# The combination of the experts' rows inside the next mixer block and inside the final block

## The chip, the cores and the metric

One core of one Trainium2 chip. The metric is device time in microseconds of one execution. TensorE (PE) multiplies, VectorE (DVE), ScalarE (ACT) and GpSimd (POOL) do the elementwise work, SyncE (SP) issues loads and stores.

## The reference

Two layers of a decoder trunk over 1024 tokens of width 1024 in float32. Each layer is a mixer (gated linear attention, chunked gMLP and a short convolution, on columns of one projection) and a mixture of 32 experts of which each token uses two.

```python
for l in range(DEPTH):
    h = rms_norm(x, attn_norm[l])
    proj = h @ w_in[l]
    ...
    x = x + mixed @ w_out[l]
    h = rms_norm(x, ffn_norm[l]).reshape(B * S, D)
    y = hier_moe(h, ...)        # two experts' rows per token, weighted and summed
    x = x + y.reshape(B, S, D)
return rms_norm(x, final_norm)
```

## The kernel before, in words

X stays in SBUF as eight tiles of 128 tokens x 1024. The program is a row of blocks with a barrier after each (`phase`, L112): setup, then for each layer `mixer`, `route`, `experts` and `combine`, and at last `final`.

- Setup loads the eight tiles of X (L161), makes constants on GpSimd (L177 to L198) and takes the squares' sum of each tile on ScalarE (L135). VectorE turns the eight sums into means (L139), GpSimd takes their power -1/2 (L143).
- A mixer works on halves of four tiles. Of half 0, ScalarE norms tile 0 (L597) and VectorE tiles 1 to 3 (L714). TensorE transposes them, bank by bank (L411), ScalarE reads each bank into hT_hi (L601), and VectorE makes the rest hT_lo (L719). Every product of float32 is three matmuls of parts hi and lo.
- The weights come in chunks of 128 rows (groups gk_u, qk, v, g, vg, conv0, conv1, out0, out1, eight chunks each). SyncE loads a chunk into one of four raw buffers (L351) once GpSimd has split the one that was there; ScalarE makes w_hi (L593), GpSimd w_lo (L378), both in rings of five; TensorE multiplies (L574). The orders of ScalarE and of TensorE are written out by hand: `high_to` says up to which chunk w_hi is made at each point, and `between` in which chunk a step of the attention is put.
- The gate chain of a half: gate logits on TensorE (L438) ahead of chunk qk3, bias on VectorE (L733), exp and ln on ScalarE (L628, L629), a scan on VectorE (L742).
- `experts` writes the experts' output rows to `y_rows` in DRAM, first experts' rows first. `combine` (L1592) loads for each tile both experts' rows, all from SyncE (L1610), through four buffers; VectorE adds them with the tokens' weights to X, two `scalar_tensor_tensor` per tile (L1628); ScalarE takes the squares (L135); then mean and power for all eight tiles. It also zeroes the mixer's state on GpSimd (L147, L148).
- `final` loads the gain (L1648), multiplies each tile by its reciprocal root and the gain (L1659) and stores it (L1652).

## Time and profile before

| | us |
|---|---|
| median of 3 runs | 1676.28 (1675.49 to 1676.36) |
| the profiled execution's own time | 1674.63 |
| its span | 1672.9 |
| busy: PE / DVE / ACT / POOL | 1475.1 / 1017.8 / 879.4 / 608.8 |
| mean granted TensorE clock | 0.952 |

The span is what the profiler saw from the first to the last instruction. Busy times are sums over stages with different limits; what a stage waits for is read from its timeline. Matmuls overlap and their ends are modelled, so their starts are the numbers to go by.

### The profile page before, as it was taken

What the parts mean: (1) busy time and instruction counts of PE and PEld (TensorE: products, weight loads), DVE (VectorE), ACT (ScalarE), POOL (GpSimd) and SP (SyncE); (2) the same over time, 40 slices, a digit from 0 to 9 for tenths busy, and PEclk for the clock granted to TensorE, in tenths of its full rate; (3) what the DMA queues carried; (4) which work ended last, traced back from release to release, by engine and by line L of the source; (5) the groups of instructions that cost most, each with busy time, mean ns of one, the idle gap of its engine ahead of it and who ended that gap; (6) DMA issues with size and microseconds to landing.
All of it is one profiled execution on the core that took longest, in us unless ns stands there. A gap on an engine that the chain in (4) does not pass through costs nothing. (4 is left out here: it accounts for less than half of the span.)

```text
span 1672.9 us, 23386 instructions
## 1 busy us (share of the span) xinstructions
PE 1475.1 (88%) x7558; PEld 1184.7 (71%) x7558; DVE 1017.8 (61%) x1451; ACT 879.4 (53%) x1391; POOL 608.8 (36%) x470
## 2 busy tenths in 40 slices
PE   5999999999569999999199999999993999999960
PEld 5778788778258877777087778878761788777750
DVE  1225322261879999998532362214438899999966
ACT  6423344232458788777354333523332788777842
POOL 4526445263222322222045354535423233322310
PEclk9999999999879999999699999999996999999985
DMA  5313233231579999996543232322334999999947
GB/s 181 90 48 91 82 96 89 53 87 57 193 268 348 376 378 366 360 361 266 212 112 86 54 87 79 101 67 69 104 98 174 342 363 362 367 368 376 367 153 284
DMA packets 139761, 335.31 MB, mean 200 GB/s; under 512 B 28176, under 2 KB 61232, under 8 KB 131504
## 3 DMA queue, kind: packets, MB, share of 16 engines
q1 hardware_dynamic: 120688, 300.86, 52.1%
q0 software_dynamic: 19008, 33.60, 5.4%
q8 instruction: 40, 0.66, 0.1%
q14 instruction: 25, 0.20, 0.0%
HBM read 323.88 MB, written 46.14 MB: 221 GB/s over the span
## 5 line engine op out<-in xcount | busy, mean ns | idle before, releaser
L378 POOL TENSOR_TENSOR w_lo<-w_raw,w_hi 128x512 fp32r<-128x512 f32 (+3 forms) x288 | 347.0, 1220 | 407.5 <-ACT w_hi L593 407.5
L1484 DVE TENSOR_TENSOR gu_lo<-R_gu,gu_hi 128x1024 fp32r<-128x1024 f32 x256 | 298.8, 1218 | 23.7 <-ACT gu_hi L1422 23.6
L1422 ACT ACTIVATE gu_hi<-R_gu 128x1024 fp32r<-128x1024 f32 x256 | 253.6, 1054 | 87.6 <-DMA R_gu<-in_w_up_dram 51.9
L593 ACT ACTIVATE w_hi<-w_raw 128x512 fp32r<-128x512 f32 (+3 forms) x288 | 156.2, 559 | 204.0 <-PE bank L574 188.7
L1553 PE MATMUL bank<-gu_hi,xT_hi 128*128 128x512 f32 x512 | 207.9, 406 | 12.4 <-DVE xT_lo L1490 12.4
L1355 POOL DMA_INDIRECT XB<-h_rows,idx_in x68 | 108.2, 1591 | 291.0 <-PE bank L1543 264.2
L1555 PE MATMUL bank<-gu_hi,xT_lo 128*128 128x512 f32 x512 | 201.6, 394 | 0.0
L1554 PE MATMUL bank<-gu_lo,xT_hi 128*128 128x512 f32 x512 | 201.0, 393 | 0.0
L574 PE MATMUL bank<-w_hi,hT_hi 128*128 128x512 f32 (+2 forms) x512 | 178.5, 349 | 0.0
L574 PE MATMUL bank<-w_lo,hT_hi 128*128 128x512 f32 (+2 forms) x512 | 172.9, 338 | 0.0
L574 PE MATMUL bank<-w_hi,hT_lo 128*128 128x512 f32 (+2 forms) x512 | 172.9, 338 | 0.0
L1380 POOL DMA_INDIRECT y_rows<-YB,idx_out x64 | 90.1, 1408 | 191.9 <-DVE YB L1531 187.8
L1484 DVE TENSOR_TENSOR dn_lo<-R_dn,dn_hi 128x1024 fp32r<-128x1024 f32 x128 | 151.5, 1225 | 8.0 <-ACT dn_hi L1422 7.8
L1422 ACT ACTIVATE dn_hi<-R_dn 128x1024 fp32r<-128x1024 f32 x128 | 128.4, 1058 | 0.0
L574 PE MATMUL bank<-hT_hi,w_hi 128*128 128x512 f32 x320 | 128.3, 401 | 0.0
L1553 PEld LDWEIGHTS bank<-gu_hi,xT_hi 128*128 128x128 f32 x512 | 97.0, 189 | 40.7 <-issue 18.5
L574 PE MATMUL bank<-hT_hi,w_lo 128*128 128x512 f32 x320 | 125.0, 391 | 0.0
L574 PE MATMUL bank<-hT_lo,w_hi 128*128 128x512 f32 x320 | 124.7, 390 | 0.0
L1555 PEld LDWEIGHTS bank<-gu_hi,xT_lo 128*128 128x128 f32 x512 | 96.9, 189 | 21.1
L1582 PE MATMUL bank<-dn_hi,hbT_hi 128*128 128x512 f32 x256 | 105.7, 413 | 6.1 <-DVE dn_lo L1484 6.1
L773 DVE COPY_PREDICATED PT<-causal,bank 128x256 f32<-128x256 int32 x32 | 12.7, 447 | 161.4 <-PE bank L459 161.4
L1554 PEld LDWEIGHTS bank<-gu_lo,xT_hi 128*128 128x128 f32 x512 | 97.1, 190 | 18.5
(234 smaller groups left out, 2818.5 us busy)
## 6 DMA issues: line engine op xcount, KB each, us to landing
R_gu<-in_w_gate_dram SPq DMA_DIRECT2D x128, 512.0 KB, 6.1
R_gu<-in_w_up_dram SPq DMA_DIRECT2D x128, 512.0 KB, 15.0
R_dn<-in_w_down_dram SPq DMA_DIRECT2D x64, 1024.0 KB, 14.4
w_raw<-in_w_in_dram SPq DMA_DIRECT2D x96, 256.0 KB, 2.8
w_raw<-in_w_out_dram SPq DMA_DIRECT2D x64, 256.0 KB, 2.7
YT<-y_rows SPq DMA_DIRECT2D x32, 512.0 KB, 7.7
w_raw<-in_w_in_dram SPq DMA_DIRECT2D x64, 192.0 KB, 2.6
h_rows<-Hr SPq DMA_DIRECT2D x16, 512.0 KB, 2.7
```

Source lines behind the costliest of these rows:

```text
L378: g.tensor_tensor(w_lo[:, n % SPLIT, 0:ncols], raw, hi.bitcast(F32), ALU.subtract).then_inc(w_lo_ready, 1)
L574: ins = mm(dst, a, b, start=(kk == 0 and m == 0), stop=(kk == KT - 1 and m == 2))
L593: a(w_hi[:, n % SPLIT, 0:ncols], w_raw[:, n % RAW, 0:ncols], ACT.Copy).then_inc(w_hi_ready, 1)
L773: v.copy_predicated(out=PT[:].rearrange("p (a b) c -> p b a c", b=2)[:, b], mask=causal2, data=banks[6 + b][:, 0:2 * P].rearrange("p (a c) ...
L1355: g.indirect_dma_start(out=XB[s][:], out_offset=None, in_=h_dram[:, :], in_offset=bass.IndirectOffsetOnAxis(ap=idx_in[s][:, 0:1], axis=0), ...
L1380: g.indirect_dma_start(out=y_dram[:, :], out_offset=bass.IndirectOffsetOnAxis(ap=idx_out[s][:, 0:1], axis=0), in_=YB[s][:], in_offset=None ...
L1422: a(hi, raw, ACT.Copy).then_inc(unit_hi[u], 1)
L1484: v.tensor_tensor(lo, raw, hi.bitcast(F32), ALU.subtract).then_inc(unit_lo[u], 1)
L1553: mm(bk_gu[s][:], xT_hi[:, k, :], gu_hi[s][:, k, :], start=first, stop=False)
L1554: mm(bk_gu[s][:], xT_hi[:, k, :], gu_lo[s][:, k, :], start=False, stop=False)
L1555: ins = mm(bk_gu[s][:], xT_lo[:, k, :], gu_hi[s][:, k, :], start=False, stop=last)
L1582: mm(bk_y[o][:], hbT_hi[:, m, :], dn_hi[:, m, cols], start=first, stop=False)
```

## The change

Setup and `combine` go, with their barriers. Constants are made in the first mixer. In layer 0 the mixer's SyncE loads four tiles of X ahead of the weights and four behind the first weights and parameters. In layer 1 it does the same with the experts' rows: ScalarE issues the second expert's rows of the first four tiles, SyncE the first expert's rows of these, and both of the other four. Each of the eight tiles has a buffer, laid over buffers that the mixer uses later. VectorE adds four tiles, norms tile 3, makes the eight hT_lo and then adds the other four. ScalarE takes a square as soon as a tile is added and norms tiles 0 to 2; the other four squares come after the copies of V in half 0. GpSimd scales the sum and takes the power tile by tile (128x1 each) for the first four and once for the others, ahead of chunk vg4. TensorE transposes tile by tile. `final` combines too, all eight tiles: there ScalarE issues all second experts' rows.

The core of the diff:

```diff
+        def row_rstds(pool, link, tiles, sumsq, rstd_ready):
+            pool.wait_ge(sumsq, tiles.stop)
+            link(nc.gpsimd.tensor_scalar(row_ss[:, tiles], row_ss[:, tiles], 1.0 / D, EPS, ALU.mult, ALU.add))
+            nc.gpsimd.tensor_tensor(row_rstd[:, tiles], row_ss[:, tiles], minus_half[:, tiles],
+                                    ALU.pow).then_inc(rstd_ready, tiles.stop - tiles.start)
+        def add_experts(dve, link, YT, j, y_loaded, added):
+            dve.wait_ge(y_loaded, 16 * TOP_K)
+            for k in range(TOP_K):
+                ins = nc.vector.scalar_tensor_tensor(out=X[:, j, :], in0=YT[:, k, :], scalar=Wtok[:, j, k:k + 1],
+                                                     in1=X[:, j, :], op0=ALU.mult, op1=ALU.add)
+                if k == 0:
+                    link(ins)
+            ins.then_inc(added, 1)
...
-                ON_ACT = (1, HT_)
+                ON_ACT = (HT_ - 1, HT_)
...
+                        def load_rows(j):
+                            if L:
+                                for k in range(1 if j < HT_ else TOP_K):
+                                    sp.dma_start(YT[j][:, k], y_view[j, :, k]).then_inc(x_loaded[j], 16)
+                            else:
+                                sp.dma_start(X[:, j, :], x_rows[:, j, :]).then_inc(x_loaded[j], 16)
...
+                        if L == 0:
+                            constants(g, link)
+                            pool.sem_inc(const_ready, 1)
+                        reset_state(pool, state_zero)
+                        for i in range(HT_):
+                            row_rstds(pool, link, slice(i, i + 1), sumsq, rstd_ready)
...
+                            if (half, name, k) == (0, "vg", 4):
+                                row_rstds(pool, link, slice(HT_, NT), sumsq, rstd_ready)
...
-                        for k in range(KT):
-                            h_transpose(k, banks[k])
+                        for i in range(HT_):
+                            if i < ON_ACT[0]:
+                                pe.wait_ge(xn_act, i + 1)
+                            else:
+                                pe.wait_ge(xn_dve, i - ON_ACT[0] + 1)
+                            for k in range(KT):
+                                ins = tr(banks[k][:, i * P:(i + 1) * P], xn[:, i, k * P:(k + 1) * P], ident[:])
+                                if i == HT_ - 1:
+                                    ins.then_inc(hT_tr, 1)
...
+                        if L:
+                            for j in range(HT_):
+                                act.dma_start(YT[j][:, 1], y_view[j, :, 1]).then_inc(x_loaded[j], 16)
+                        for i in range(HT_):
+                            if i:
+                                act.wait_ge(sumsq, i)
+                            square(0, i, SQ[:])
+                            if i:
+                                norm_tile(0, i - 1)
...
+                            if half + 1 < HALVES:
+                                for i in range(HT_):
+                                    act.wait_ge(sumsq, (half + 1) * HT_ + i)
+                                    square(half + 1, i, VG[:].rearrange("p i c -> p (i c)"))
...
+                        if L:
+                            for j in range(HT_, NT):
+                                add_experts(dve, link, YT[j], j, x_loaded[j], added)
+                        dve.wait_ge(state_zero, 2)
...
-        def combine():
...
+                        for j in range(NT):
+                            sp.dma_start(YT[j][:, 0], y_view[j, :, 0]).then_inc(y_loaded[j], 16)
+                            if j == 0:
+                                sp.dma_start(gain[:], final_norm.rearrange("(a d) -> a d", a=1).broadcast_to([P, D])
+                                             ).then_inc(gain_loaded, 16)
...
+                        for j in range(NT):
+                            act.dma_start(YT[j][:, 1], y_view[j, :, 1]).then_inc(y_loaded[j], 16)
+                        for j in range(NT):
+                            act.wait_ge(added, j + 1)
+                            if j:
+                                act.wait_ge(sumsq, j)
+                            square_row(sq[:], j, sumsq)
...
+                        for j in range(NT):
+                            row_rstds(pool, link, slice(j, j + 1), sumsq, rstd_ready)
...
+                        for j in range(NT):
+                            add_experts(dve, link, YT[j], j, y_loaded[j], added)
+                            if j == 0:
+                                dve.wait_ge(gain_loaded, 16)
+                            else:
+                                store_ready(j - 1)
+                        store_ready(NT - 1)
...
-            combine()
```

SyncE at the layer boundary, before (YT holds the experts' rows, w_raw a chunk of weights; semaphores keep the name of their number's first use):

```order
L1610 DMA YT<-y_rows 128x1024 [waits pool_step]
L1610 DMA YT<-y_rows 128x1024
L116 UNCONDITIONAL_BRANCH
L341 UNCONDITIONAL_BRANCH [waits barrier_Pool_Activation_PE_DVE_SP_release]
L343 DMA gain_col<-in_attn_norm_dram 128x8
L351 DMA w_raw<-in_w_in_dram 128x272 x4
L353 DMA wspT<-in_w_spatial_dram 128x512
L355 DMA gk_up<-in_w_gk_up_dram 16x256
...
L365 DMA cw<-in_w_conv_dram 128x6
L351 DMA w_raw<-in_w_in_dram 128x272 [waits w_lo_ready] x4
```

and in the changed kernel:

```order
L327 DMA gain_col<-in_attn_norm_dram 128x8
L333 DMA YT<-y_rows 128x1024 x4
L345 DMA w_raw<-in_w_in_dram 128x272 x4
L347 DMA wspT<-in_w_spatial_dram 128x512
...
L357 DMA sp_bias<-in_b_spatial_dram 128x4
L359 DMA cw<-in_w_conv_dram 128x6
L333 DMA YT<-y_rows 128x1024 x8
L345 DMA w_raw<-in_w_in_dram 128x272 [waits w_lo_ready] x4
L345 DMA w_raw<-in_w_in_dram 128x512 [waits w_lo_ready] x24
```

The rows of four tiles stand ahead of the first weights, those of the other four behind the parameters and ahead of the fifth chunk; no wait stands between them.

VectorE from the first mixer instruction of layer 1 to the gate bias, before (E_2 and Z are gate buffers):

```order
L1628 SCALAR_TENSOR_TENSOR X<-YT,Wtok,X 128x1024 [waits x_loaded7,sumsq0]
L139 TENSOR_SCALAR row_ss<-row_ss 128x8 [waits mean_square0]
L116 UNCONDITIONAL_BRANCH
L708 UNCONDITIONAL_BRANCH [waits barrier_Pool_Activation_PE_DVE_SP_release]
L714 TENSOR_SCALAR xn<-X,row_rstd 128x1024 x3
L719 SCALAR_TENSOR_TENSOR hT_lo<-bank,gain_col,hT_hi 128x512 [waits hT_hi_ready,x_loaded0]
L719 SCALAR_TENSOR_TENSOR hT_lo<-bank,gain_col,hT_hi 128x512 [waits hT_hi_ready] x7
L733 TENSOR_SCALAR Z<-bank,gk_bias 128x512 [waits gk_ready,x_loaded1]
L733 TENSOR_SCALAR Z<-bank,gk_bias 128x512 [waits gk_ready]
L737 SCALAR_TENSOR_TENSOR E_2<-Z 128x1024 [waits bank_read6,bank_read7]
```

and in the changed kernel:

```order
L146 SCALAR_TENSOR_TENSOR X<-YT,Wtok,X 128x1024 [waits x_loaded3]
L146 SCALAR_TENSOR_TENSOR X<-YT,Wtok,X 128x1024 [waits dve_step]
L747 TENSOR_SCALAR xn<-X,row_rstd 128x1024 [waits rstd_ready]
L752 SCALAR_TENSOR_TENSOR hT_lo<-bank,gain_col,hT_hi 128x512 [waits hT_hi_ready,gain_loaded]
L752 SCALAR_TENSOR_TENSOR hT_lo<-bank,gain_col,hT_hi 128x512 [waits hT_hi_ready] x7
L146 SCALAR_TENSOR_TENSOR X<-YT,Wtok,X 128x1024 [waits x_loaded4]
L146 SCALAR_TENSOR_TENSOR X<-YT,Wtok,X 128x1024 [waits dve_step]
...
L146 SCALAR_TENSOR_TENSOR X<-YT,Wtok,X 128x1024 [waits x_loaded7]
L146 SCALAR_TENSOR_TENSOR X<-YT,Wtok,X 128x1024 [waits dve_step]
L775 TENSOR_SCALAR Z<-bank,gk_bias 128x512 [waits gk_ready,gk_loaded,state_zeroed]
```

Eight adds stand between the last hT_lo and the gate bias, and VectorE norms one tile where it normed three.

ScalarE at the same place, in the changed kernel (SQ is scratch, row_ss the sums of squares):

```order
L626 DMA YT<-y_rows 128x1024 x4
L133 ACTIVATE SQ,row_ss<-X 128x1024 [waits added]
L133 ACTIVATE SQ,row_ss<-X 128x1024 [waits added,sumsq]
L618 ACTIVATE xn<-X,row_rstd 128x1024 [waits rstd_ready]
L133 ACTIVATE SQ,row_ss<-X 128x1024 [waits added,sumsq]
L618 ACTIVATE xn<-X,row_rstd 128x1024 [waits rstd_ready]
L133 ACTIVATE SQ,row_ss<-X 128x1024 [waits added,sumsq]
L618 ACTIVATE xn<-X,row_rstd 128x1024 [waits rstd_ready]
L605 ACTIVATE w_hi<-w_raw 128x272 [waits raw_loaded0]
...
L605 ACTIVATE w_hi<-w_raw 128x272 [waits raw_loaded3]
L622 ACTIVATE hT_hi<-bank,gain_col 128x512 [waits hT_transposed,gain_loaded]
L622 ACTIVATE hT_hi<-bank,gain_col 128x512 [waits hT_transposed] x4
L605 ACTIVATE w_hi<-w_raw 128x272 [waits raw_loaded0]
```

Squares and norms alternate, a norm one tile behind its square, and the first w_hi comes after the third norm.

## Rows read from the trace of the kernel before

**Rows 1.** Timeline of the layer boundary: start us, us, engine, line, operation, count

```profile
809.32 14.97 SPq L1610 DMA_DIRECT2D YT<-y_rows  x16
...
813.00 20.69 DVE L1628 SCALAR_TENSOR_TENSOR X<-YT,Wtok,X 128x1024 f32<-128x1024 f32 x16 [9.06 <-DMA YT<-y_rows]
...
835.16 1.67 POOL L143 TENSOR_TENSOR row_rstd<-row_ss,minus_half 128x8 f32<-128x8 f32 x1 [25.48 <-DVE row_ss L139]
...
837.62 1.15 ACT L597 ACTIVATE xn<-X,row_rstd 128x1024 f32<-128x1024 f32 x1 [2.75 <-PEq L119]
...
839.87 5.83 PE L411 MATMUL bank<-ident,xn 128*128 128x128 f32 x32 [36.66 <-DVE xn L714]
...
845.46 0.37 PE L574 MATMUL bank<-w_hi,hT_hi 128*128 128x272 f32 x1
```

**Rows 2.** Timeline of the start, layer 0

```profile
4.54 1.06 ACT L135 ACTIVATE sq<-X 128x1024 f32<-128x1024 f32 x1 [2.47 <-DMA X<-in_x_dram]
...
5.79 1.06 ACT L135 ACTIVATE sq<-X 128x1024 f32<-128x1024 f32 x1
...
19.56 6.38 PE L411 MATMUL bank<-ident,xn 128*128 128x128 f32 x32 [19.56 <-DVE xn L714]
...
25.70 0.37 PE L574 MATMUL bank<-w_hi,hT_hi 128*128 128x272 f32 x1
```

**Rows 3.** Timeline of the end, and VectorE's adds (minimum, median, maximum ns)

```profile
1626.42 15.25 SPq L1610 DMA_DIRECT2D YT<-y_rows  x16
...
1630.12 2.62 DVE L1628 SCALAR_TENSOR_TENSOR X<-YT,Wtok,X 128x1024 f32<-128x1024 f32 x2 [9.09 <-DMA YT<-y_rows]
...
1658.79 9.65 DVE L1659 SCALAR_TENSOR_TENSOR X<-X,row_rstd,gain_f 128x1024 f32<-128x1024 f32 x8 [6.18 <-DMA gain_f<-in_final_norm_dram]
...
L1628 DVE SCALAR_TENSOR_TENSOR X<-YT,Wtok,X x32: 1279/1285/1286, 813.0 to 1649.9; 128x1024 f32<-128x1024 f32 x32
```

**Rows 4.** Windows: busy and count of PE, PEld, DVE, ACT, POOL, granted clock, DMA share, GB/s

```profile
820.00:825.00 5.00, 0.00 (x0) 0.00 (x0) 4.86 (x5) 2.30 (x4) 0.00 (x0) 0.50 1.03 414
...
839.80:844.30 4.50, 4.43 (x21) 4.46 (x22) 0.91 (x2) 3.32 (x7) 2.94 (x4) 0.50 0.75 178
...
844.30:848.80 4.50, 4.50 (x39) 4.50 (x38) 4.41 (x7) 3.77 (x8) 1.79 (x3) 1.00 0.60 155
```

**Rows 5.** Groups of lines by form, GpSimd's powers of 16 and 8 columns

```profile
L391 POOL TENSOR_TENSOR hr<-hs,minus_half 128x16 f32<-128x16 f32 x4 | 11.6, 2903 | 0.6
...
L143 POOL TENSOR_TENSOR row_rstd<-row_ss,minus_half 128x8 f32<-128x8 f32 x3 | 5.0, 1665 | 60.5 <-DVE row_ss L139 60.5
```

**Rows 6.** GpSimd beside VectorE: router stage (ns), then a split beside the scan

```profile
L1155 DVE SCALAR_TENSOR_TENSOR Hr<-X,rs,ffn_gain x10: 1271/3357/3421, 435.0 to 1265.6; 128x1024 f32<-128x1024 f32 x10
...
L1048 POOL TENSOR_TENSOR Hr<-Hr,ffn_gain x6: 2356/3322/3324, 436.2 to 1261.3; 128x1024 f32<-128x1024 f32 x6
...
876.24 3.27 POOL L378 TENSOR_TENSOR w_lo<-w_raw,w_hi 128x512 fp32r<-128x512 f32 x1
```

**Rows 7.** w_raw, w_hi, w_lo, hT_hi, hT_lo in the opening of a mixer (ns)

```profile
L593 ACT ACTIVATE w_hi<-w_raw x9: 430/432/632, 840.2 to 851.8; 128x272 fp32r<-128x272 f32 x8, 128x512 fp32r<-128x512 f32 x1
...
L378 POOL TENSOR_TENSOR w_lo<-w_raw,w_hi x8: 756/767/777, 840.7 to 850.8; 128x272 fp32r<-128x272 f32 x8
...
L601 ACT ACTIVATE hT_hi<-bank,gain_col x32: 670/689/727, 22.4 to 1038.5; 128x512 fp32r<-128x512 f32 x32
...
L719 DVE SCALAR_TENSOR_TENSOR hT_lo<-bank,gain_col,hT_hi x8: 742/743/752, 23.2 to 27.8; 128x512 fp32r<-128x512 f32 x8
```

**Rows 8.** Timeline, layer 1: the gate bias on VectorE, first matmul of chunk v0

```profile
867.53 1.53 DVE L733 TENSOR_SCALAR Z<-bank,gk_bias 128x512 f32<-128x512 f32 x2 [18.60 <-PE bank L438]
...
881.94 0.39 PE L574 MATMUL bank<-w_hi,hT_hi 128*128 128x512 f32 x1
```

**Rows 9.** Timeline, layer 1: split of chunk g4, and its first matmul

```profile
905.99 1.29 POOL L378 TENSOR_TENSOR w_lo<-w_raw,w_hi 128x512 fp32r<-128x512 f32 x1 [1.62 <-ACT w_hi L593]
...
921.92 0.50 PE L574 MATMUL bank<-w_hi,hT_hi 128*128 128x512 f32 x1
```

More of the change, by code:

```diff
@@ L727, in _ @@
                             hT_low(0, k, k)
+                        if L:
+                            for j in range(HT_, NT):
+                                add_experts(dve, link, YT[j], j, x_loaded[j], added)
+                        dve.wait_ge(state_zero, 2)
+                        if L == 0:
+                            dve.wait_ge(const_ready, 1)
                         for half in range(HALVES):
```

191 lines of the change are left out of this document (73 added, 118 removed).

## Prediction

> **What bounds the kernel now.** I read the page first, then the timeline of the three places where rows of X are loaded or combined, then the windows with the granted clock, then single lines. Inside a mixer TensorE is the bound: its busy share is full, and the matmuls of a chunk follow each other without a gap. So time is lost or won only where TensorE stands still, and that is at the start of each mixer and at the end of the program. At the layer boundary [rows 1] the reader sees one strictly serial chain: row loads from 809.32, sixteen adds on VectorE from 813.00 to 833.69, the last square, the power for eight tiles at 835.16, a barrier, the norm at 837.62, 32 transposes from 839.87, the first projection matmul at 845.46. In layer 0 [rows 2] it is the same with loads in place of adds: the first square at 4.54, the first matmul at 25.70. At the end [rows 3] the adds start at 1630.12, and the eight final multiplications run from 1658.79 to 1668.44, 4.46 us before the span of 1672.9 ends.
>
> Three prices follow from rows. An add is 1.285 us [rows 3], 2.57 us for a tile. Loads run at 414 GB/s [rows 4], so 512 KB take 1.27 us, and the first lands 3.7 us after its issue [rows 1]. Transposes come every 0.21 us while the granted clock is 0.5, the lower level of 1.2 GHz (21 in 4.5 us); the clock went to 1.00, 2.4 GHz, some 4.4 us after they began [rows 4].
>
> **A price that the diff does not show: turns between VectorE and GpSimd.** The same multiply of a 128x1024 tile by a gain takes 1.27 us at its shortest and 3.36 us at its median in the router stage, where GpSimd multiplies tiles too [rows 6]. A weight split on GpSimd takes 1.29 us alone [rows 9], and 3.27 us beside VectorE's scan [rows 6]. Both engines wait for each other's whole instruction when both read two tensors of SBUF. VectorE's adds are such instructions. Before, they had no GpSimd work beside them; now they have.
>
> What a one-column power costs no row shows. 16 columns take 2.90 us and 8 take 1.66 us [rows 5], a slope of 0.155 us; carried on to one column it is 0.57 us. The bounds are 0.1 us and 1.66 us. With the small scale-and-add ahead of it (I take 0.15 us) I count 0.7 us of turn for each tile and about 1.0 us of latency with its waits. I let them wait whole adds, since [rows 6] show whole waits and no shared ones; if small operations slip through, it is the first rival.
>
> The Trainium skill (SBUF — State Buffer, "Who interferes with whom") calls the shared pair of ports an exclusive lock held for the whole instruction, whatever the operation's size. By it the end of the program comes out slower than now, as below; with no lock for small operations it would come out faster.
>
> **Layer 0.** Removed: four of eight squares ahead of the norm, a barrier, three transposes' tiles of waiting. Now the gain's load is issued first, so the first square starts about 4.9 instead of 4.54. ScalarE works square, square, norm, square, norm, square, norm: 4 x 1.25 (start to start) [rows 2] + 3 x 1.15 [rows 1] = 8.5 us, plus some 0.4 us of waiting: third norm done at 13.7. TensorE transposes tile by tile, 8 x 0.22 = 1.8 us; the third burst is 13.8 to 15.6, the fourth to 17.4, which hides VectorE's norm of tile 3. After bank 0 is done (15.9), one hT_hi of 0.69 and one hT_lo of 0.74 [rows 7] with two handovers give the first matmul at 17.6, against 25.70: 8.1 us. The slow pace of the transposes lasted here until about 25, 5.4 us from their start [rows 2]; from 13.8 on that is 19.2, so 1.6 us of matmuls run at half pace and cost 0.8. **Gain 7.3 us** (bounds 6 and 9). The constants on GpSimd end at 5.7 as before and are free.
>
> **Layer 1, up to the first matmul.** Both rows of tile 0 must have landed: 809.4 + 3.7 + 1.27 = 814.3. Adds of four tiles are 10.3 us, handovers 0.3, and three turns of 0.7 for the reciprocal roots of tiles 0 to 2 give 826.9. Loads (4 MB by 822) are not behind, and ScalarE's four DMA issues, at most 0.94 us each (sixteen in 14.97 us with waits) [rows 1], are over before the first square could start. Square 1.25 and norm of tile 2 1.15: 829.4. Two bursts of transposes, the fourth from 831.2; bank 0 done at 831.4; ScalarE's four w_hi of 0.43 [rows 7] are done by 831.1; hT_hi, hT_lo, first matmul at 833.2, against 845.46: 12.3 us. Half pace for the first 0.6 us costs 0.3.
>
> **Layer 1, the weights.** SyncE now has four more loads ahead of the first weights and eight ahead of the fifth. Rows (8.39 MB) and weights and parameters (0.95 MB) at 0.414 MB per us take 22.6 us; the last rows land near 834.5 and chunk 4 of the weights behind them, near 834.8. Its w_hi, then the split of 0.77 us [rows 7] make it ready at 836.2; TensorE wants it at 833.2 + 4 x 1.5 = 839. The cover is 3 us. But ScalarE stands at that w_hi with three hT_hi behind it, and the later splits take turns with the second half's adds (up to 1.28 us each), while a 272-column chunk is gone in 1.5 us. I count 1.0 us of stall (bounds 0 and 4).
>
> **Layer 1, the gate chain.** The other four tiles' adds stand between VectorE's last hT_lo (838.4) and its gate bias, which waited for TensorE until 867.53 [rows 8], 22.1 us after the first matmul. That is now 856.3. The adds need 10.3 us, and turns with about ten splits up to another 12: done between 848.7 and 860.7. I take 860, late by almost 4 us. Behind it ScalarE waits with the following w_hi; the split that it releases last ended at 879.51 [rows 6] and TensorE wanted that chunk at 881.94 [rows 8], a slack of 2.4. With TensorE's own stall this leaves about 2.0 us (bounds 0 and 4). **Gain of layer 1: 12.3 - 0.3 - 1.0 - 2.0 = 9.0 us** (bounds 4 and 14.5).
>
> **Moved work in the mixers.** In each layer four squares (5.0 us) now stand between ScalarE's V copies and its next w_hi. The split of that chunk was at 905.99, and TensorE took it at 921.92 [rows 9]: 14.6 us of slack after the split's end, so nothing. One four-column power on GpSimd among 256-column chunks is hidden by the same stretch. If that cover were gone it would be 10 us in all.
>
> **The end.** It is one engine's length now. Tile 0 has both rows at 1631.4. Tile 1's first expert's row stands third on SyncE's queue, behind the gain (0.5 MB), with ScalarE's queue beside it. In order of issue it lands at 1635.2, at equal shares at 1636.5. I take the second. Service in order of issue would make the sum 1.3 us better. The Trainium skill (DMA: Bandwidth & Descriptors, "Queues, rings and completion order") says that a DMA engine takes packets from its queues in turn, which gives the later of the two times. Tile 1 is added by 1639.2. Six more tiles take two adds and a store multiply (3 x 1.285) plus 0.7 of turns, 4.6 each: 1666.8. Then square, root and last multiply, 1.25 + 1.2 + 1.28 + handover: 1670.6. Add the 4.46 us of today's ending: 1675.0. The overlap that is won (eight multiplies under the adds) is eaten by the gain's load, the turns and the tail. **Loss 2.1 us** (bounds: gain 3.7, loss 4).
>
> **Sum.** 7.3 + 9.0 - 2.1 = 14.2 us off the profiled execution's 1674.63, 1660.4. The median of the runs stands 1.65 us above that execution; off 1676.28 it gives 1662.1, and I say **1662 us**.
>
> **Rivals.**
> 1. *Small GpSimd operations and splits do not hold the adds up.* For it: nothing in the trace shows a one-column operation beside an add. Against: the whole waits of [rows 6]. Then layer 0 stays, layer 1 starts at 831.0 and the gate chain is on time (14.0), the end gains 2.4: 23.7 us, 1652.6. Chance 0.17.
> 2. *The opening of layer 1 starves.* The weights' 3 us of cover or the 2.4 us of the gate chain are spent, and the clock stays at its lower level through the gappy bursts. Layer 0 gives 5.5, layer 1 4.5, the end loses 3: 7 us, 1669. For it: bursts of 1.8 us with pauses of 0.8 have not the unbroken run that came before the rise in [rows 4]. Chance 0.15.
> 3. *Slower: two issuing queues halve the load rate.* All loads of before were SyncE's; no row shows rows coming from two queues. The 9.34 MB ahead of chunk 4 and the 8.91 MB of the end then set both places. With r in MB per us, chunk 4 starts at 811.8 + 9.34/r + 1.7 against 851.5 before, and the last multiply ends at 1628.9 + 8.91/r + 6.3 against 1668.44: losses of 9.34/r - 38 and 8.91/r - 33.2, against 7.3 won in layer 0. They meet at 232 GB/s; at half the present rate, 205 GB/s, the kernel is 10.5 us slower, 1687. Against: the engines that carry the data are already full from one queue (share 1.03) [rows 4]. Chance 0.03.
> 4. *The moved squares do cost.* ScalarE's 5 us in V and later waits eat the win: 1672. Chance 0.05; the slack in [rows 9] speaks against it.
>
> **Numbers.** Forecast 0.60, rivals 0.17, 0.15, 0.03, 0.05. 0.2% (3.3 us) is about what a measurement of this kernel can tell from no change. Faster by more: all of forecast, rival 1, nearly all of 2 and most of 4, 0.95; within: 0.02; slower: 0.03. The range takes in rivals 1 and 2: 1652 to 1669.
>
> **What would show it.** Layer 0's first matmul at 17 to 18; layer 1's at 833 us less layer 0's gain (about 826 in the new profile's time). Adds of tiles 4 to 7 with medians above 1.6 us and splits near 2.5 beside them; adds of 1.28 throughout would be rival 1. A gap on TensorE between the gate matmuls and the v chunks of about 2 us. The last stretch from the first row load to the end should be 48 to 49 us against 46.5. The forecast is wrong if that stretch is shorter than 45, if DMA shows near 200 GB/s while rows load, or if TensorE stands in the g chunks.

## The result

The changed kernel takes 1650.82 us, the median of four runs (1650.34 to 1654.28), against 1675.88 us (1675.06 to 1676.36) for the kernel before on the same chip: a ratio of 0.9855, 95% interval 0.9838 to 0.9872. In a second set of rounds on another chip the same two kernels took 1653.45 us (1651.02 to 1653.99) and 1676.04 us (1672.33 to 1678.09), a ratio of 0.9873 (0.9857 to 0.9890). The forecast was 1662 us with a range of 1652 to 1669: right in sign, 11 us too slow, and the first median lies 1.2 us below the range. The size came out close to rival 1 (1652.6 us), whose mechanism held only in part: GpSimd's one-column operations did not hold VectorE's adds up, its weight splits did.

The profiled execution after the change took 1650.34 us, its span is 1648.5 us against 1672.9, and the mean granted clock 0.954.

The opening of layer 0, in the timeline (answers to [rows 2]):

```profile
5.01 1.06 ACT L133 ACTIVATE SQ<-X 128x1024 f32<-128x1024 f32 x1 [2.96 <-DMA X<-in_x_dram]
...
8.68 6.43 PE L427 MATMUL bank<-ident,xn 128*128 128x128 f32 x32 [8.68 <-ACT xn L618]
...
10.67 1.57 PEld L427 LDWEIGHTS bank<-ident,xn 128*128 128x128 f32 x8 [0.45 <-ACT xn L618]
...
12.60 0.75 DVE L747 TENSOR_SCALAR xn<-X,row_rstd 128x1024 f32<-128x1024 f32 x1 [12.60 <-POOL row_rstd L139]
...
12.75 2.12 PEld L427 LDWEIGHTS bank<-ident,xn 128*128 128x128 f32 x16 [0.51 <-ACT xn L618]
...
16.14 0.36 PE L586 MATMUL bank<-w_hi,hT_hi 128*128 128x272 f32 x1 [1.03 <-POOL w_lo L374]
...
16.70 0.19 PEld L586 LDWEIGHTS bank<-w_hi,hT_hi 128*128 128x128 f32 x1 [0.17 <-DVE hT_lo L752]
...
17.36 0.19 PEld L586 LDWEIGHTS bank<-w_hi,hT_hi 128*128 128x128 f32 x1 [0.23 <-DVE hT_lo L752]
```

The transposes start at 8.68 instead of 19.56, tile by tile under the norms, and the first projection matmul at 16.14 instead of 25.70. Then, every 0.66 us, TensorE waits for the next hT_lo of VectorE: the first chunk writes into the banks from which hT_lo is still being read.

The boundary and the opening of layer 1 (answers to [rows 1]):

```profile
798.46 0.34 SPq L327 DMA_DIRECT2D gain_col<-in_attn_norm_dram  x1
...
798.47 1.93 ACTq L626 DMA_DIRECT2D YT<-y_rows  x4
798.85 2.13 SPq L333 DMA_DIRECT2D YT<-y_rows  x4
...
805.02 10.24 DVE L146 SCALAR_TENSOR_TENSOR X<-YT,Wtok,X 128x1024 f32<-128x1024 f32 x8 [11.94 <-DMA YT<-y_rows]
...
809.17 1.45 POOL L139 TENSOR_TENSOR row_rstd<-row_ss,minus_half 128x1 f32<-128x1 f32 x1
...
812.53 1.97 PE L427 MATMUL bank<-ident,xn 128*128 128x128 f32 x8 [20.18 <-ACT xn L618]
...
816.94 0.55 POOL L139 TENSOR_TENSOR row_rstd<-row_ss,minus_half 128x1 f32<-128x1 f32 x1
...
821.36 0.36 PE L586 MATMUL bank<-w_hi,hT_hi 128*128 128x272 f32 x1 [1.03 <-DVE hT_lo L752]
...
825.67 0.43 ACT L605 ACTIVATE w_hi<-w_raw 128x272 fp32r<-128x272 f32 x1 [3.00 <-DMA w_raw<-in_w_in_dram]
...
828.70 15.98 DVE L146 SCALAR_TENSOR_TENSOR X<-YT,Wtok,X 128x1024 f32<-128x1024 f32 x8
...
844.83 1.51 DVE L775 TENSOR_SCALAR Z<-bank,gk_bias 128x512 f32<-128x512 f32 x2
```

From the first load to the first projection matmul it is 22.9 us (821.36 - 798.46) where it was 36.1 [rows 1]. The eight adds of the first half take 10.24 us, 1.28 each, although GpSimd's power of one column runs beside them and is itself stretched from 0.55 to 1.45 us. The adds of the second half take 15.98 us, stretched by the weight splits, and end at 844.68, 0.15 us ahead of the gate bias. The adds and the splits from 826 to 846, by line (ns: minimum, median, maximum; start of first and last):

```profile
L146 DVE SCALAR_TENSOR_TENSOR X<-YT,Wtok,X x8: 1394/2196/2312, 828.7 to 842.5; 128x1024 f32<-128x1024 f32 x8
...
L374 POOL TENSOR_TENSOR w_lo<-w_raw,w_hi x11: 771/2243/2275, 826.2 to 845.8; 128x512 fp32r<-128x512 f32 x7, 128x272 fp32r<-128x272 f32 x4
```

The gate bias itself waited for TensorE's logits and not for the adds: it starts 0.73 us after their second matmul in layer 1 (844.10) as in layer 0 (38.31 and 39.04).

The end (answers to [rows 3]):

```profile
1604.62 0.33 SPq L1648 DMA_DIRECT2D YT<-y_rows  x1
...
1609.47 2.60 DVE L146 SCALAR_TENSOR_TENSOR X<-YT,Wtok,X 128x1024 f32<-128x1024 f32 x2 [10.26 <-DMA YT<-y_rows]
...
1615.09 2.61 DVE L146 SCALAR_TENSOR_TENSOR X<-YT,Wtok,X 128x1024 f32<-128x1024 f32 x2 [3.01 <-DMA YT<-y_rows]
1617.61 1.28 DVE L1679 SCALAR_TENSOR_TENSOR X<-X,row_rstd,gain_f 128x1024 f32<-128x1024 f32 x1
...
1628.19 1.59 POOL L139 TENSOR_TENSOR row_rstd<-row_ss,minus_half 128x1 f32<-128x1 f32 x1
...
1629.82 1.28 DVE L1679 SCALAR_TENSOR_TENSOR X<-X,row_rstd,gain_f 128x1024 f32<-128x1024 f32 x1 [0.44 <-POOL row_rstd L139]
...
1641.49 1.28 DVE L1679 SCALAR_TENSOR_TENSOR X<-X,row_rstd,gain_f 128x1024 f32<-128x1024 f32 x1
...
1643.70 1.28 DVE L1679 SCALAR_TENSOR_TENSOR X<-X,row_rstd,gain_f 128x1024 f32<-128x1024 f32 x1 [0.93 <-POOL row_rstd L139]
```

The first add comes 4.85 us after the first load, the second tile waits 3.0 us for its row, and from then on a tile takes 3.98 us on average (1617.61 to 1641.49 for six). VectorE is held up only by the late root of every second tile, 0.44 us, and by that of the last, 0.93. The prediction had 4.6 us a tile.

Both kernels were profiled twice (the second pair are `e0_before` and `e9_after_again` below). Cut at the first and last matmul of each stage, the difference lies here, in us:

| stage | predicted gain | pair 1 | pair 2 |
|---|---|---|---|
| start to layer 0's first expert matmul | 7.3 | 7.8 | 6.8 |
| layer 0, first to last expert matmul | 0 | 3.0 | -0.7 |
| from there to layer 1's first expert matmul | 9.0 | 11.4 | 11.9 |
| layer 1, first to last expert matmul | 0 | -0.4 | 1.3 |
| from there to the end | -2.1 | 2.6 | 3.6 |
| sum | 14.2 | 24.4 | 23.0 |

### The profile page after: what moved, and what is told of

It reads as the page before. It is cut to its first block and busy times, and to the rows that moved or that the text cites. A ratio compares the mean times of both kernels' runs of the same rounds, so it can differ in the third digit from the quotient of the medians.

```text
span 1648.5 us, 23335 instructions
## 1 busy us (share of the span) xinstructions
PE 1481.6 (90%) x7558; PEld 1187.6 (72%) x7558; DVE 1020.8 (62%) x1444; ACT 881.0 (53%) x1395; POOL 642.7 (39%) x501
## 5 line engine op out<-in xcount | busy, mean ns | idle before, releaser
L374 POOL TENSOR_TENSOR w_lo<-w_raw,w_hi 128x512 fp32r<-128x512 f32 (+3 forms) x288 | 354.4, 1247 | 389.8 <-ACT w_hi L605 389.8
L1422 POOL DMA_INDIRECT y_rows<-YB,idx_out x64 | 94.3, 1474 | 189.1 <-DVE YB L1573 176.3
L586 PEld LDWEIGHTS bank<-w_hi,hT_hi 128*128 128x128 f32 x512 | 96.5, 189 | 20.4 <-issue 5.5
```

The lines of the kernel that those rows point to most:

```text
L374: g.tensor_tensor(w_lo[:, n % SPLIT, 0:ncols], raw, hi.bitcast(F32), ALU.subtract).then_inc(w_lo_ready, 1)
L586: ins = mm(dst, a, b, start=(kk == 0 and m == 0), stop=(kk == KT - 1 and m == 2))
L1422: g.indirect_dma_start(out=y_dram[:, :], out_offset=bass.IndirectOffsetOnAxis(ap=idx_out[s][:, 0:1], axis=0), in_=YB[s][:], in_offset=None ...
```

## The experiments

Kernels are the changed one with the edit shown; the output stays the reference's in all. Executions of one kernel differ by 1.5 to 6 us (1650.3 to 1654.3 us for the changed one), and the table above shows where a part of that lies: in the expert stages, which no edit touches. So most verdicts rest on the length of the stage that was edited.

**The kernel before, profiled again (`e0_before`).**

> The kernel before, profiled a second time. Between the two profiles shown, the expert stage of layer 0, which the change does not touch, became 3.0 us shorter (328.0 to 325.0 us from its first to its last matmul). Theory A (variation from execution to execution: over the four other kernels profiled since, the stage took 324.7 to 326.6 us): this profile shows 325 to 327 us. Rival B (a systematic effect of the change): 328 us again.

The expert stage of layer 0 took 325.0 us and that of layer 1 327.3 (328.0 and 325.6 in the first profile); the time was 1673.94 us. Over all fourteen profiles of the two kernels and the variants the two stages took 324.7 to 328.4 us, whatever the edit. Theory A: the 3.0 us are variation, not the change.

**All rows issued by SyncE (`e1_sp_only`).**

```diff
-                                for k in range(1 if j < HT_ else TOP_K):
+                                for k in range(TOP_K):
...
-                            for j in range(HT_):
-                                act.dma_start(YT[j][:, 1], y_view[j, :, 1]).then_inc(x_loaded[j], 16)
...
-                            sp.dma_start(YT[j][:, 0], y_view[j, :, 0]).then_inc(y_loaded[j], 16)
+                            for k in range(TOP_K):
+                                sp.dma_start(YT[j][:, k], y_view[j, :, k]).then_inc(y_loaded[j], 16)
...
-                        for j in range(NT):
-                            act.dma_start(YT[j][:, 1], y_view[j, :, 1]).then_inc(y_loaded[j], 16)
```

> SyncE issues the loads of both experts' rows, in the second layer's mixer and at the end; ScalarE issues none. An issue of such a load takes 0.48 us on SyncE in the profile after the change. Theory A (the DMA engines' bytes bound the opening, and the two queues only share them): the first four tiles' 4 MB land at the same time, the weights and the second half's rows are issued 4 x 0.48 = 1.9 us later behind data that has not landed yet; the time stays within 1 us of the changed kernel (1651 to 1652). Rival B (two queues feed the DMA engines better than one): the first tile lands 1 to 2 us later in both places and the kernel is 2 to 4 us slower (1653 to 1655).

1654.20 us (1650.78 to 1655.28) by runs that vary as much as the two theories differ. The timeline of VectorE in layer 1, with the block's first load at 801.37, tells more:

```profile
806.75 2.61 DVE L146 SCALAR_TENSOR_TENSOR X<-YT,Wtok,X 128x1024 f32<-128x1024 f32 x2 [10.76 <-DMA YT<-y_rows]
810.47 7.78 DVE L146 SCALAR_TENSOR_TENSOR X<-YT,Wtok,X 128x1024 f32<-128x1024 f32 x6 [1.11 <-DMA YT<-y_rows]
```

With one queue the first tile is there after 5.4 us. With two it is 6.6 in the profile after the change, but that is the latest of nine traces with this opening: the other eight have 5.8 to 6.1. The first half's last add ends 16.9 us after the start with one queue, 16.8 with two (16.1 to 16.4 in the other eight), and the first projection matmul comes 23.3 us after the start, against 22.2 to 22.9 in the nine. At the end of the program the first add comes 4.9 us after the first load with one queue as with two (4.9; 4.8 to 5.4 over all traces), and the end is 43.5 us (43.9). So rival B fell: no first tile is later with one queue. Theory A holds at the end; in layer 1 the one trace with a single queue has the earlier first tile and a first matmul 0.4 to 1.1 us later, so whether the second issuing queue gains a little there stays open.

What delays the first tile at the boundary isn't shown to be the second queue either. In `e8_all` and `e10_end_lag4` below two queues issue the rows too, but the 4 KB gain is loaded behind them and not ahead, and the first tile is there after 5.3 and 5.2 us. The Trainium skill (DMA: Bandwidth & Descriptors, "Queues, rings and completion order") has a DMA engine take packets from its queues in turn; the runs here neither confirm nor refute it, as the first add of the end comes after 4.9 us with one queue and with two.

**The end as before, the boundary fused (`e2_old_end`).**

```diff
-        final()
+        combine()
+        final()
```

(with `combine` and `final` as they were before the change)

> The first boundary stays fused with the mixer, the end is again a combination block followed by a separate last norm. Theory A (what the profile after the change shows is the end's price: 44.0 us against 46.5 from the last expert matmul on): 2.5 us slower than the changed kernel, 1653.3. Rival B (the prediction's term: the fused end loses 2.1 us, and the profiled end was flattered by something else): 2 us faster than the changed kernel, 1648.7.

1656.38 us (1652.73 to 1656.91), against 1652.6 and 1654.2 for `e4_gain_later` and `e1_sp_only` in the same rounds, which keep the fused end. From the first row load (1605.54) to the end of the span (1651.4) it takes 45.9 us, where the fused end has 43.9 and 44.0; the expectation's 44.0 and 46.5 are counted from the same point.

```profile
1609.20 20.68 DVE L1672 SCALAR_TENSOR_TENSOR X<-YT,Wtok,X 128x1024 f32<-128x1024 f32 x16 [9.07 <-DMA YT<-y_rows]
...
1637.64 9.65 DVE L1704 SCALAR_TENSOR_TENSOR X<-X,row_rstd,gain_f 128x1024 f32<-128x1024 f32 x8 [6.37 <-DMA gain_f<-in_final_norm_dram]
```

So fusing the end gains about 2 us. Theory A; the prediction's loss is refuted.

**A wide operation on GpSimd at the end, two inputs (`e5_wide_pool`), one input (`e11_wide_one_input`), one column (`e12_narrow_pool`).**

```diff
+                        link(nc.gpsimd.memset(W[:], 1.0))
                         for j in range(NT):
                             row_rstds(pool, link, slice(j, j + 1), sumsq, rstd_ready)
+                            link(nc.gpsimd.tensor_tensor(W[:, 0:512], W[:, 0:512], W[:, 512:1024], ALU.mult))
```

In the second the added line has `tensor_scalar(W[:, 0:512], W[:, 0:512], 1.0, None, ALU.mult)`, in the third the `tensor_tensor` has one column. W is a scratch tile.

> At the end GpSimd does one more operation behind each tile's root: a two-input multiplication of 128x512 on a scratch tile; the output stays the reference's. In the profile after the change the one-column operations took 1.17 and 1.6 us beside VectorE's adds, and the adds kept their 1.28 us and a spacing of 1.2 to 1.3 us. Theory A (turns are taken when GpSimd's operation is wide, and then VectorE pays for it): an add or multiply of VectorE starts 0.5 to 1 us late once per tile, and the end is 4 to 8 us longer than 43.9 us. Rival B (GpSimd alone waits, whatever the width): VectorE's spacing stays 1.2 to 1.3 us; only GpSimd's own time per tile grows from 3.0 to some 4.3 us against the period of 3.98, and the end is up to 3 us longer by late roots.

> As the kernel with the wide GpSimd operation at the end (128x512, two inputs; multiplies of VectorE took 2.30 us beside it, the end 50.3 us), but with a tensor_scalar of 128x512, one input. The output stays the reference's. Theory A (what counts is two inputs from SBUF on both engines, as the prediction has it): VectorE's operations keep 1.28 us and the end is within 1 us of 44. Rival B (any wide GpSimd operation makes VectorE wait): 2 us and more for one VectorE operation in three, the end 48 us or more.

> The same place, with a two-input operation on one column. The output stays the reference's. Theory A (width decides what VectorE pays, one column costs it nothing; GpSimd's third operation fits before the next tile's sum or is a little late): VectorE's operations at 1.28 us throughout, the end 44 to 46 us, more only by late roots. Rival B (one more turn lost per tile, of whatever width): 50 us.

The times are 1659.35 us (1658.94 to 1660.42), 1652.06 and 1652.56 (one run each).

The store multiplies of VectorE and the added operation, by line (ns: minimum, median, maximum; start of first and last), first with the wide two-input operation:

```profile
L1682 DVE SCALAR_TENSOR_TENSOR X<-X,row_rstd,gain_f x8: 1276/2296/2298, 1622.0 to 1652.9; 128x1024 f32<-128x1024 f32 x8
...
L1674 POOL TENSOR_TENSOR W_f<-W_f x8: 1250/2068/2073, 1618.4 to 1652.8; 128x512 f32<-128x512 f32 x8
```

with the wide one-input operation:

```profile
L1682 DVE SCALAR_TENSOR_TENSOR X<-X,row_rstd,gain_f x8: 1280/1630/1633, 1618.1 to 1645.1; 128x1024 f32<-128x1024 f32 x8
...
L1674 POOL TENSOR_SCALAR W_f<-W_f x8: 1486/2267/2268, 1615.0 to 1645.0; 128x512 f32<-128x512 f32 x8
```

and with one column:

```profile
L1682 DVE SCALAR_TENSOR_TENSOR X<-X,row_rstd,gain_f x8: 1279/1282/1286, 1619.8 to 1646.0; 128x1024 f32<-128x1024 f32 x8
...
L1674 POOL TENSOR_TENSOR W_f<-W_f x8: 179/190/992, 1616.8 to 1645.9; 128x1 f32<-128x1 f32 x8
```

VectorE's multiply grows by 1.02, 0.35 and 0.00 us; the end is 50.3, 45.4 and 44.2 us long against 43.9. GpSimd waits in all three (2.07 against 1.25, 2.27 against 1.49, 0.99 against 0.18). So GpSimd waits beside VectorE's instruction at any of these widths. What VectorE pays hangs on GpSimd's operation: nothing for one column, 1.02 us for 512 columns of two inputs. That is the first expectation's theory A (the end 6.4 us longer) and the third's theory A. VectorE's price is not simply GpSimd's own time: the one-input operation takes longer alone than the two-input one (1.49 against 1.25 us) and costs VectorE a third as much. For it neither theory held fully.

**More work ahead of the gate bias (`e6_gate_extra`).**

```diff
+                            link(v.memset(PT[:], 0.0))
+                            for _ in range(8):
+                                link(v.scalar_tensor_tensor(out=flat(PT), in0=flat(PT), scalar=Wtok[:, 0, 0:1],
+                                                            in1=flat(PT), op0=ALU.mult, op1=ALU.add))
                         dve.wait_ge(state_zero, 2)
```

> In both layers VectorE does a memset and eight more 128x512 scalar_tensor_tensor on a scratch tile between the second half's adds and the gate bias, some 5 to 6 us of work; the output stays the reference's. Theory A (the prediction's: the gate chain already ends late by 2 us, so every microsecond there counts): in the second layer the mixer from its first projection matmul to the first expert matmul grows from 451.1 us by 5 to 6 us. Rival B (the chain has slack, as the profile after the change shows no gap of TensorE there): in both layers it grows by no more than 3 us, and less in the first layer, where there are no adds ahead of it.

1660.08 us (1658.54 to 1661.91). The expectation speaks of both layers, but the added lines stand inside `if L:`, so only layer 1 has the extra work (eight of the added operations in the whole trace). Layer 0, where the stretch from the first projection matmul to the first expert matmul stays at 451.3 us, says nothing of the slack there. In layer 1 it grows from 451.1 to 459.0, by 7.8 us, with the added work taking 8.1 (VectorE's timeline, then TensorE's):

```profile
844.60 0.48 DVE L767 MEMSET PT<- 128x512 f32 x1
845.12 7.51 DVE L769 SCALAR_TENSOR_TENSOR PT<-PT,Wtok 128x512 f32<-128x512 f32 x8
852.67 1.41 DVE L779 TENSOR_SCALAR Z<-bank,gk_bias 128x512 f32<-128x512 f32 x2
```

```profile
861.32 0.79 PE L586 MATMUL bank<-hT_hi,w_hi 128*128 128x512 f32 x1 [4.79 <-POOL w_lo L374]
```

So the prediction saw the right chain in layer 1: the adds leave it some 0.3 us (up to 0.9 against the kernels with the same opening, whose stretch is 451.1 to 451.8 us), and all behind it is paid. Only the 2 us of lateness were not there, as the adds ended earlier than predicted. Theory A's mechanism held; its 5 to 6 us were the estimate of the added work, which took 8.1. Rival B fell in layer 1 and was not tested in layer 0.

**The second half's rows behind the eighth weight chunk (`e3_weights_first`).**

```diff
+                            if n == KT - 1:
                                 for j in range(HT_, NT):
                                     load_rows(j)
```

(the loop stood under `if n == RAW - 1`, behind the fourth chunk and the parameters)

> In the second layer the second half's expert rows (4 MB) are issued behind the eighth weight chunk instead of ahead of the fifth. In the profile after the change ScalarE waited 3.0 us for that fifth chunk, and the projection lost 1.2 us of its lead there. Theory A (the loss is the queue position): first matmul as now, the weight cast of chunk 4 no longer waits for DMA, 1.0 to 1.3 us faster than the changed kernel, 1649.6. Rival B (the loss is TensorE's pace at the start, half clock and the low part of the first operand): within 0.4 us of the changed kernel. Against both: the second half's rows land later and their adds push the gate chain, slower by 1 us or more.

1657.86 us (1655.73 to 1661.71). The fifth chunk was on time, but the ninth stood behind the 4 MB instead (ScalarE, then TensorE):

```profile
838.67 1.88 ACT L606 ACTIVATE w_hi<-w_raw 128x512 fp32r<-128x512 f32 x3 [8.65 <-DMA w_raw<-in_w_in_dram]
```

```profile
841.76 0.50 PE L587 MATMUL bank<-hT_hi,w_hi 128*128 128x512 f32 x1 [4.76 <-POOL w_lo L375]
```

The mixer of layer 1 takes 457.2 us, 6 more. The edit moves the second half's rows of X in layer 0 as well, which the expectation leaves out: its mixer takes 452.8 us, 1.5 more. Both theories fell: the hole moves with the block of loads. 4 MB at 0.414 MB per us are 10.1 us; ScalarE stood for 8.65 of them, TensorE for 4.76 at once. Behind the fourth chunk the same block made ScalarE stand 3.0 us and TensorE some 0.5. The third, that the second half's adds come late and push the gate chain, didn't happen (they ended at 840.59, while TensorE still stood for the weights).

**The gain at the end one row later (`e4_gain_later`).**

```diff
-                            if j == 0:
+                            if j == 1:
                                 sp.dma_start(gain[:], final_norm.rearrange("(a d) -> a d", a=1).broadcast_to([P, D])
```

> At the end the load of the last norm's gain (512 KB) is issued behind the second tile's row and not behind the first's. In the profile after the change the second tile landed 10.6 us after the start of the stage, when the first one's adds had ended 3.1 us before. 512 KB are 1.25 us at 416 GB/s. Theory A (VectorE's adds bound the end after the first landings): 1.3 us faster than the changed kernel, 1649.5. Rival B (a later gain makes the first store's multiply late, and the order of adds and multiplies on VectorE gives it back): within 0.4 us.

1652.56 us (1650.72 to 1656.49); the end takes 43.6 us, 0.3 less. Rival B's number (within 0.4), but by a reason that neither had. In VectorE's program the wait for the gain stands behind the first tile's adds, so the second tile was held by the gain instead:

```profile
1615.53 2.61 DVE L146 SCALAR_TENSOR_TENSOR X<-YT,Wtok,X 128x1024 f32<-128x1024 f32 x2 [2.71 <-DMA gain_f<-in_final_norm_dram]
```

**Four edits together (`e8_all`), and a longer lag at the end (`e10_end_lag4`), beside the changed kernel again (`e9_after_again`).** The rows are split two and two; the 4 KB gain of the first norm goes behind the first four tiles' rows; the 512 KB gain at the end goes behind the second tile's row (then the fifth's); the multiply stands two tiles (then four) behind its adds. The diff is that of `e10_end_lag4`, without the move of the 4 KB load:

```diff
+                            if n == RAW - 1 or n == KT - 1:
+                                for j in range(HT_, HT_ + 2) if n == RAW - 1 else range(HT_ + 2, NT):
+                                    load_rows(j)
...
-                            if j == 0:
+                            if j == 4:
                                 sp.dma_start(gain[:], final_norm.rearrange("(a d) -> a d", a=1).broadcast_to([P, D])
...
-                            if j == 0:
-                                dve.wait_ge(gain_loaded, 16)
-                            else:
-                                store_ready(j - 1)
-                        store_ready(NT - 1)
+                            if j == 4:
+                                dve.wait_ge(gain_loaded, 16)
+                            if j >= 4:
+                                store_ready(j - 4)
+                        for j in range(NT - 4, NT):
+                            store_ready(j)
```

> Four edits in places that the profiles tell apart. (1) The 4 KB gain of the first norm is loaded behind the first four rows and not ahead of them: first projection matmul 0.5 us earlier after the block's start in layer 1 (22.5 to 22.0). (2) The second half's rows are issued two behind the parameters and two behind the eighth weight chunk: with all behind the parameters the fifth chunk came late (1.2 us lost), with all behind the eighth chunk the ninth came late (5.0 us lost, 457.2 us of mixer against 451.1); theory A (each hole is the DMA time of the rows ahead): 449.5 to 450.5 us in layer 1; rival B (both holes appear): 452 or more. (3) At the end the gain load behind the second tile's row, 0.3 us as measured. (4) At the end VectorE's multiply of a tile comes two tiles behind its adds and not one: it waited 0.5 us for the root in every second tile and 0.9 us before the last. Theory A (VectorE then has no wait from the second tile on): the end is 2.2 us shorter, 41.5 us; rival B (the roots, which wait for VectorE's turn ends, stay the limit): 43 us or more. Sum by theory A: 4 us faster than the changed kernel, 1647.

> The changed kernel again, on the same chip and in the same rounds as the next kernel, to compare the two, and to see how its phases vary: first matmul of layer 0 at 16 us, of layer 1 22 us after its block's start, the end 44 us, the expert stages anywhere from 324.7 to 328.4 us each, so the whole 1650 to 1656.

> As the kernel with four edits, but at the end the gain is loaded behind the fifth tile's row and a tile's multiply stands four tiles behind its adds. With a lag of two VectorE stood still 2.5 us for the third tile, whose row waited for the gain's 512 KB, and 0.7 us before the last multiply; the end took 42.0 us. Theory A (VectorE's 24 operations at 1.2 to 1.3 us are the bound once rows arrive in time): 5.0 us to the first add, 24 operations in 30.0, and 4.5 us behind: 39.5 us. Rival B (rows arrive at 2.5 us a tile and stores queue behind the last multiplies): 42 us again. Whole kernel by A 5 us faster than the changed kernel, by B 3.

`e8_all`: 1650.82 us (1647.36 to 1651.79), a ratio of 0.9865 (0.9849 to 0.9882) to the kernel before. The changed kernel has 0.9855 and 0.9873, so the 4 us by which theory A had it faster don't show in the whole time; only the stages of its trace tell a gain. The end takes 42.0 us, between theory A (41.5) and rival B (43 or more), as the third tile's row now came late:

```profile
1616.52 2.61 DVE L146 SCALAR_TENSOR_TENSOR X<-YT,Wtok,X 128x1024 f32<-128x1024 f32 x2 [2.50 <-DMA YT<-y_rows]
```

The mixer of layer 1 takes 450.5 us, by theory A, and the ninth chunk starts 12.90 us after the first where it was 13.36. With the 4 KB load behind the rows it is 28.2 us (and 28.0 in `e10_end_lag4`) from layer 0's last expert matmul to the first projection matmul, where the unedited openings have 28.3 to 29.0: some 0.4 us, as expected, though hardly beyond their spread. In layer 0 the first projection matmul comes at 15.3 us in both kernels, where the unedited openings have 15.8 to 16.6. `e9_after_again`: 1653.45 us, all stages as expected. `e10_end_lag4`: 1645.70 us (1645.37 to 1647.09), a ratio of 0.9830 (0.9815 to 0.9844) to the kernel before, where the changed kernel has 0.9873 in the same rounds. VectorE's timeline at the end, in which nothing but one row is waited for:

```profile
1608.51 12.95 DVE L146 SCALAR_TENSOR_TENSOR X<-YT,Wtok,X 128x1024 f32<-128x1024 f32 x10 [10.69 <-DMA YT<-y_rows]
...
1623.65 2.61 DVE L146 SCALAR_TENSOR_TENSOR X<-YT,Wtok,X 128x1024 f32<-128x1024 f32 x2 [1.00 <-DMA YT<-y_rows]
...
1633.60 6.06 DVE L1679 SCALAR_TENSOR_TENSOR X<-X,row_rstd,gain_f 128x1024 f32<-128x1024 f32 x5
```

The end takes 40.4 us against 44.0 in `e9_after_again`: theory A (39.5) but for that row (1.0 us), and the fastest kernel of the study. Here the two intervals of the ratios stand apart.

## Why the prediction was right in sign and wrong in size

The forecast was too slow because one step failed, the price of turns: the time that VectorE's adds were to lose beside GpSimd. It was charged for one-column operations, which cost VectorE nothing, and too high for the weight splits. Term by term:

**Layer 0, 7.3 us.** Held: 7.8 and 6.8. Inside, two terms were off and about cancelled. The first matmul came 1.5 us earlier than the 17.6 predicted, about 1.0 of it because ScalarE's four squares and three norms take 7.7 us (5.01 to 12.69) where I had 8.5 and 0.4 of waiting; against that, the mixer behind it lost 1.7 us where I had 0.8 (see moved work). And the 0.8 us that I charged to half pace is there, but for another reason. The pace had risen before the projection began: eight transposes' weight loads took 1.57 us at 10.67, the next sixteen 2.12 us at 12.75. In layer 1 the windows show it as the granted clock, of which 0.50 is 1.2 GHz and 1.00 is 2.4 GHz:

```profile
816.00:820.00 4.00, 3.89 (x23) 3.49 (x22) 0.75 (x1) 3.23 (x8) 2.73 (x5) 0.61 1.03 421
820.00:824.00 4.00, 2.94 (x19) 2.12 (x17) 3.38 (x5) 2.67 (x5) 1.05 (x2) 1.00 1.02 404
```

What costs is chunk 0, 2.36 us from its first matmul to the next chunk's instead of 1.59 before: TensorE follows hT_lo at 0.66 us each. Tile by tile, all eight banks become complete only with the fourth tile's transposes; before, the early banks were done first.

**Layer 1 up to the first matmul, 12.3 - 0.3 us.** Measured 13.2 us, with no half pace (821.36 is past the rise). The first tile was there 6.6 us after the start, where I had 5.0, and that was more than made up by the term that failed: *three turns of 0.7 us for the reciprocal roots*. They cost nothing: VectorE's adds stand back to back, eight in 10.24 us.

**The weights, 1.0 us.** Right mechanism, smaller: ScalarE did stand 3.0 us for the fifth chunk, and 0.5 us of it reached TensorE, at the ninth chunk (13.36 us after the first matmul against 12.88 in layer 0; 13.7 in `e9_after_again`). `e8_all` takes that back. The 0.8 us of chunk 0 came on top here as well, which I had not counted.

**The gate chain, 2.0 us.** Mis-sized to the full: 0. I let ten splits cost the adds up to 12 us and took 21.6 us for the eight adds (and the parts don't give the 2.0: done at 860, wanted at 856.3, slack 2.4 leave 1.3); they took 15.98, so the eight splits beside them, six of 512 and two of 272 columns, cost 5.7 us over the first half's 10.24. That is 0.7 us for each, where the prediction had up to 1.2; the signs that it named were there (adds of 2.2 us in the median beside splits of 2.2 to 2.3). `e5_wide_pool` gives about the same price in another place, 1.0 us per 128x512 two-input operation. So the splits' half of rival 1 is refuted too. `e6_gate_extra` shows that the chain itself was read rightly, with 0.3 us to spare.

**Moved work, 0.** Held within what the trace resolves. Of the 1.7 and 1.9 us that the layers lost between first projection and first expert matmul, 0.8 and 1.2 are lost by the ninth chunk. In layer 0 another 0.4 goes between the last matmul of the mixer and the first transpose of the router block (2.51 us against 2.13; 2.20 in layer 1); that leaves 0.6 in both layers (0.8 and 0.3 by the second pair) for all that stands between. Neither was tested.

**The end, -2.1 us.** Wrong in sign: it gained 2.6 and 3.6. The stretch from the first row load takes 43.9 us where I had 48 to 49 and called less than 45 a sign of being wrong. The landings were right in number (first add at 4.9 us, second tile at 10.5, predicted 5.0 and 10.1), but they don't show the equal shares of two queues by which I had them: with one queue (`e1_sp_only`) the second tile's adds start after 10.1 us as well. The step that failed is *two adds and a store multiply plus 0.7 of turns, 4.6 us each*. It is 3.98 us, which makes 3.7 us less in six tiles; the tail is 1.3 us shorter than I had it (6.9 us from the last add to the end, for 8.2), less 0.3 by which the second tile came later. Of the 0.7 us of turns nothing is left: VectorE's three operations start 3.7 us apart in a tile whose root is in time, and what it waits for in the others is the root, 0.44 us in every second tile. The whole waits of [rows 6] are whole waits of GpSimd; on VectorE's side they were those of 1024-column work on GpSimd, and I carried them over to one column, from the far end of the range. `e12_narrow_pool` puts one more one-column operation per tile there, and VectorE's multiply keeps 1.28 us. At the end rival 1 is right, in mechanism and number (gain 2.4).

**Expert stages, 0.** 3.0 us of the first pair's difference are here, and the second pair has 0.7 with the other sign; the spread between executions covers it (`e0_before`), and I count it as no part of the change. Without these stages the two pairs give 21.8 and 22.3 us, where the prediction had 14.2: 4.7 to 5.7 us of the miss at the end, 2.4 to 2.9 in layer 1. That the whole time comes within 2 us of rival 1's is partly luck: rival 1 had 14.0 us in layer 1, where 11.4 and 11.9 were measured, and the first pair's expert stages make up the difference.

**The rule on the lock.** GpSimd's one-column operation takes 0.99 instead of 0.18 us beside VectorE's 128x1024 operations. The Trainium skill (SBUF — State Buffer, "Who interferes with whom") has an exclusive lock for a whole instruction, whatever the operation is, and on GpSimd's side the trace agrees. By the same rule VectorE should wait out a whole instruction of GpSimd that got its turn. On VectorE's side the measurements differ, and they decide: 0.00 us beside one column, and 0.35 us beside a one-input operation that takes 1.49 us alone.

## What to carry to other kernels

Where two engines hold each other up, each side has a price of its own (here 0.8 us for GpSimd's one-column operation and nothing for VectorE's add). A row of the engine that waits does not give the other's, so look for, or run, the small operation beside the wide one before charging it. In a chain that alternates, put the dependent step far enough behind (here four tiles) that neither a root nor a late 512 KB load can hold the engine that bounds it; and look where in the program order a wait stands, not only when its transfer is issued. A block of loads ahead of a ring of four buffers leaves a hole behind it wherever it is put, as long as what the chunks already loaded can't cover (0.5 us of TensorE's time in one place, 4.8 at once in the other); cut in two it left none.

## What the runs showed of the hardware

- GpSimd's 128x1 operations took 0.18 to 0.57 us alone and up to 0.99 to 1.6 us beside VectorE's 128x1024 adds, which kept 1.28 us. A 128x512 operation of GpSimd lengthened VectorE's by 1.02 us with two inputs and by 0.35 us with one.
- Rows issued by one queue and by two landed alike at the end of the program: first add after 4.9 us with both (4.8 to 5.4 over all traces), second tile's adds after 10.1 and 10.5 us. At the layer boundary, behind a 4 KB load, the first add came after 5.4 us with one queue and 5.8 to 6.6 with two; with two queues and the 4 KB load behind the rows after 5.2 and 5.3. One trace has one queue, so the causes aren't parted.
- TensorE's pace doubled in spite of pauses of 0.5 to 1.5 us between the first bursts of transposes: 5.0 us after they began in layer 0, 6.6 us in layer 1, where the granted clock goes from 0.50 to 1.00. In the first 25 us of the program the granted clock reads 1.00 in both kernels even where transposes come at 0.21 us as at 0.50 elsewhere; there the spacing tells the pace, not the column.
- The stage of the experts varied from 324.7 to 328.4 us between executions of kernels that are the same there.
